# Modulation groups 6 to 9 accumulated on VectorE amid the convolution, and the low parts of three convolution tiles formed by an adding DMA

## What was changed

The chunks of groups 6 to 9 are no longer TensorE's; VectorE's accumulated part now begins at group 6. Its 72 steps (56 before) are laid out anew: ten among the taps of the convolution (`LATE_IN`), two after it, the others amid the output, pooling and attention stages, with four new ones in `plan` between the first value tile and the first query tile. The set of four groups 12 to 15 becomes two sets of two, and the sets with the modulation of the second and third norm are turned inside the last tile ahead of them (`last_tile`, `update_steps`). The early ring has four slots in place of five. The low parts of tiles 5, 7 and 9 are made without VectorE: ScalarE writes the negated, rounded weights into `w_lo`, and a DMA that adds puts the weights on top, issued by GpSimd between the eighth and the ninth of the 16 spreading DMAs. Three of the tap matrices move to other places in memory. The diff, without a hunk that only moves two functions up:

```diff
--- before.py
+++ after.py
@@ -80,11 +80,11 @@
 
 def plan():
 
-    items = [("pick_h",), ("sk", 0), ("own_h",), ("sv", 0), ("late_sum", 3), ("sq", 0), ("late_turn", 8), ("split", 2), ("sq", 1), ("br", 0), ("scores", 0), ("late", 2)]
+    items = [("pick_h",), ("sk", 0), ("own_h",), ("sv", 0), ("late", 4), ("late_sum", 5), ("sq", 0), ("late_turn", 9), ("split", 2), ("sq", 1), ("br", 0), ("scores", 0), ("late", 2)]
     fill = [("br", 1), ("br", 2), ("br", 3), ("rg", 0), ("rg", 1), ("rg", 2)]
     for g in range(GROUPS - 1):
         items += [("split", 2 * g + 3), ("late", 2), ("sk", g + 1), ("late", 2), ("after", g), fill[2 * g], ("attend", g)]
-        items += [("split", 2 * g + 4), ("late", 2), ("sv", g + 1), fill[2 * g + 1], ("late_sum", 4 + g), ("scores", g + 1), ("late_turn", 9 + g)]
+        items += [("split", 2 * g + 4), ("late", 2), ("sv", g + 1), fill[2 * g + 1], ("late_sum", 6 + g), ("scores", g + 1), ("late_turn", 10 + g)]
         items += [("late", 2)] if g < 2 else []
     items += [("rope",), ("gain2",), ("split", 9), ("rk", 0), ("after", 3), ("rq", 0), ("attend", 3), ("gates", "br")]
     items += [("split", 10), ("rk", 1), ("rq", 1), ("rg", 3), ("ret_scores", 0), ("split", 11), ("rk", 2), ("psb", 0), ("ret_scores", 1)]
@@ -209,17 +209,23 @@
 N_FIRST = MOD_CHUNKS * FIRST_GROUPS
 FIRST_RING = 8
 CHUNK_RING = 3
-EARLY_RING = 5
-
-
-MOD_SETS = ((0, 1), (1, 1), (2, 1), (3, 1), (4, 2), (6, 4), (10, 2), (12, 4), (16, 2), (18, 2), (20, 2), (22, 2))
+EARLY_RING = 4
+
+
+MOD_SETS = ((0, 1), (1, 1), (2, 1), (3, 1), (4, 2), (6, 4), (10, 2), (12, 2), (14, 2), (16, 2), (18, 2), (20, 2), (22, 2))
 MAX_SET = 4
-M_CONV_GATE, M_POOL_NORM, M_POOL_GATE, M_MIX_NORM = (i + 1 for i in range(4, 8))
-
-
-LATE_GROUP = 10
+M_CONV_GATE, M_POOL_NORM, M_POOL_GATE, M_MIX_NORM = (i + 1 for i in (4, 5, 6, 8))
+
+
+LATE_GROUP = 6
 N_EARLY = MOD_CHUNKS * LATE_GROUP
 N_LATE = N_CHUNKS - N_EARLY
+
+
+DMA_LOW = (N_CONV + 5, N_CONV + 7, N_CONV + 9)
+
+
+LATE_IN = ((7, 10, 13), (7, 10, 13), (8, 11), (8, 11))
 
 
 def reads_of(g):
@@ -304,9 +310,6 @@
         g_lo = blocks(place("g_lo", var + 16 * K, 4096, F32R), T)
         v = var + 32 * K
         mod_chunk = place("mod_chunk", v, CHUNK_RING * 2 * MOD_G, F32)[:, :].rearrange("p (s k c) -> p s k c", s=CHUNK_RING, k=2)
-        early_chunk = [mod_chunk[:, i] for i in range(CHUNK_RING)]
-        early_chunk += [place(f"early_chunk_{i}", var + (92 + 4 * i) * K, 2 * MOD_G, F32)[:, :].rearrange("p (k c) -> p k c", k=2)
-                        for i in range(EARLY_RING - CHUNK_RING)]
         csil = blocks(place("csil", v + 12 * K, KB * PAD_W, F32), PAD_W)
         one_col = place("one_col", v + 14 * K, PAD_W, F32)
         c2_silu = place("c2_silu", v + 14 * K + 256, KB, F32)
@@ -319,6 +322,7 @@
         gs_flat = place("gs_sb", v1 + 16 * K, 4096, F32)
         gs_sb = blocks(gs_flat, T)
         first_chunk = [t[:, :].rearrange("p (s k c) -> p s k c", s=4, k=2) for t in (y_flat, gs_flat)]
+        early_chunk = [first_chunk[1][:, i] for i in range(EARLY_RING)]
         sa = blocks(place("sa", v1 + 32 * K, 2048, F32), T)
         sq = blocks(place("sq", v1 + 40 * K, 2048, F32), T)
 
@@ -328,7 +332,7 @@
         spread = place("spread", spread_at, 8 * SPREAD_W, F32)[:, :].rearrange("p (m g t) -> p m g t", m=2, g=4)
         quad_at = [spread_at + 32 * SPREAD_W + 512 * QUADS * k for k in range(5)]
         assert quad_at[-1] + 512 * QUADS <= v
-        quad_at += [v + 16 * K, v + 18 * K, v1 + 48 * K + 4 * (N_OWN_CONST + TB * OWN + 8)]
+        quad_at += [v1 + 40 * K, v1 + 42 * K, v1 + 48 * K + 4 * (N_OWN_CONST + TB * OWN + 8)]
         quad = [place(f"quad_{k}", o, 128 * QUADS, F32)[:, :].rearrange("p (i g c) -> p i g c", i=QUADS, g=4) for k, o in enumerate(quad_at)]
         PW = T + 2 * POOL_PAD
         vpad = place("vpad", v1, 2 * PW, F32)[:, :].rearrange("p (m t) -> p m t", m=2)
@@ -417,6 +421,7 @@
         first_in = [sem(f"first_chunk_loaded_{i}") for i in range(FIRST_RING)]
         chunk_in = [sem(f"mod_chunk_loaded_{i}") for i in range(EARLY_RING)]
         late_in = [sem(f"late_chunk_loaded_{i}") for i in range(CHUNK_RING)]
+        w_negated, lo_added = sem("w_negated"), sem("w_lo_added")
         w_hi_done, w_lo_done = sem("w_hi_done"), sem("w_lo_done")
         tile_done = sem("tile_done")
         half_ready = sem("half_ready")
@@ -477,6 +482,7 @@
         SHIFT = {0: (0, 0), 2: (1, 0), 3: (2, 0)}
         GAIN = {0: "norm_g", 2: "norm_g", 3: "g_norm1"}
         GAIN_AT = {0: 0, 2: 8, 3: 0}
+        NORM_SET = {2: M_POOL_NORM - 1, 3: M_MIX_NORM - 1}
         NORM_NO = {0: 0, 2: 1, 3: 2}
         FILL = {0: 0, 1: 1, 2: 2, 3: 4}
         GATE = {"conv": (0, 2), "pool": (1, 2)}
@@ -497,7 +503,11 @@
 
         def split_done(engine, n):
 
-            engine.wait_ge(w_lo_done, n + 1)
+            if n in DMA_LOW:
+                engine.wait_ge(w_hi_done, n + 1)
+                engine.wait_ge(lo_added, 16 * (DMA_LOW.index(n) + 1))
+            else:
+                engine.wait_ge(w_lo_done, n + 1 - len([i for i in DMA_LOW if i < n]))
 
         def first_slot(c):
 
@@ -586,11 +596,7 @@
             def load_chunk(c):
 
                 slot = (c - N_FIRST) % EARLY_RING
-                if c >= N_FIRST + EARLY_RING:
-
-                    sp.wait_ge(mod_read, c - EARLY_RING + 1)
-                else:
-                    sp.wait_ge(mods_ready, FIRST_GROUPS)
+                sp.wait_ge(mod_read, c - EARLY_RING + 1)
                 sp.dma_start(early_chunk[slot], mod_stream[c // MOD_CHUNKS, c % MOD_CHUNKS]).then_inc(chunk_in[slot], 16)
 
             load(2)
@@ -613,6 +619,9 @@
 
             pool.wait_ge(const_in_s, 16)
             for k in range(KB):
+                if k == 5:
+
+                    pool.wait_ge(sq_used, KB)
                 dw = c_stage[:, C_QDW + 4 * QUADS * k:C_QDW + 4 * QUADS * (k + 1)].rearrange("p (i g) -> p i g", g=4)
                 nc.gpsimd.tensor_tensor(quad[k], c_stage[:, C_QEYE:C_QEYE + 32].unsqueeze(1).unsqueeze(1).broadcast_to([P, QUADS, 4, 32]),
                                         dw.unsqueeze(3).broadcast_to([P, QUADS, 4, 32]), ALU.mult).then_inc(quads_built, 1)
@@ -626,21 +635,31 @@
                     pool.wait_ge(quads_built, KB)
                 else:
                     pool.wait_ge(pe_taps_done, 2 * j)
-                for s, g in SPREAD_ORDER:
+                for i, (s, g) in enumerate(SPREAD_ORDER):
+                    if i == 8 and j:
+                        n = N_CONV + 2 * j + 3
+                        pool.wait_ge(w_negated, j)
+                        pool.dma_start(w_lo[:, n % 2].bitcast(F32), w_raw[:, n % 2], accum_op=ALU.add).then_inc(lo_added, 16)
                     t = FIRST_PE_TAP + s
                     pool.dma_start(spread[32 * s:32 * s + 32, :, g, :], ypad[32 * g:32 * g + 32, :, t:t + SPREAD_W]).then_inc(y_spread, 16)
 
+            late_loaded = [0]
+
+            def load_late(n):
+
+                for l in range(late_loaded[0], late_loaded[0] + n):
+                    c, slot = N_EARLY + l, (N_EARLY + l - N_FIRST) % CHUNK_RING
+                    if l >= CHUNK_RING:
+
+                        pool.wait_ge(late_step, l - CHUNK_RING + 1)
+                    pool.dma_start(mod_chunk[:, slot], mod_stream[c // MOD_CHUNKS, c % MOD_CHUNKS]).then_inc(late_in[slot], 16)
+                late_loaded[0] += n
+
+            pool.wait_ge(mods_ready, FIRST_GROUPS)
+            load_late(CHUNK_RING)
             for j in range(4):
                 spread_y(j)
-
-            for c in range(N_EARLY, N_CHUNKS):
-                slot = (c - N_FIRST) % CHUNK_RING
-                if c >= N_EARLY + CHUNK_RING:
-
-                    pool.wait_ge(late_step, c - CHUNK_RING - N_EARLY + 1)
-                else:
-                    pool.wait_ge(mod_read, N_EARLY)
-                pool.dma_start(mod_chunk[:, slot], mod_stream[c // MOD_CHUNKS, c % MOD_CHUNKS]).then_inc(late_in[slot], 16)
+                load_late(len(LATE_IN[j]) if j < 3 else N_LATE - late_loaded[0])
 
         @block.tensor
         def _(pe):
@@ -732,6 +751,8 @@
                         for k in range(KB):
                             three(last_out(n, h)[m], w_hi[:, n % 2, k, c], w_lo[:, n % 2, k, c], src_hi[:, k, HALF[h]], src_lo[:, k, HALF[h]],
                                   k == 0, k == KB - 1, (tile_done if h and m else half_ready) if k == KB - 1 else None)
+                        if h == 0 and m == 1:
+                            mod_turn(NORM_SET[u])
                         if h == 1 and m == 0:
                             stat_of_half(u, n, 0)
 
@@ -827,7 +848,8 @@
                                             skip_group_check=True)
                 last.then_inc(mod_summed, 1)
 
-            LATE_AT = {(N_POOL + 2, 1): (mod_turn, 6), (N_POOL + 5, 1): (late_sum, 1), (N_POOL + 7, 3): (late_sum, 2)}
+            LATE_AT = {(N_CONV + 8, 0): (late_sum, 0), (N_CONV_OUT + 2, 3): (late_sum, 1),
```

(52 more changed lines are left out.)

## What the kernel has to compute

```python
# layer 0 (convolution) and layer 1 (pooling)
h = _rms(x, norm_g[i]) * (1 + sc) + sh        # sh, sc, gt from silu(c) @ w_mod[i] + b_mod[i]
x = x + gt * mixer(h)

def _conv_mixer(h, w_in, dw, db, ln_g, ln_b, w_out):
    a, b, g = jnp.split(h @ w_in, 3, axis=-1)
    y = a * jax.nn.sigmoid(b)
    y = depthwise_conv(y, dw, width=31) + db
    y = jax.nn.silu(_layernorm(y, ln_g, ln_b)) * jax.nn.silu(g)
    return y @ w_out

def _pool_mixer(h, w_in, w_grp, scale, w_out):
    v, g = jnp.split(h @ w_in, 2, axis=-1)
    pooled = window_means_of_four_widths(v) - v
    y = grouped_product(pooled, w_grp) * scale
    return (y * jax.nn.silu(g)) @ w_out

# second block: shift1, scale1, gate1, shift2, scale2, gate2 = silu(c_2) @ w_ada + b_ada
# attention and retention on the normalized, modulated x, then a feed-forward layer
```

## The kernel as it stood

| | before |
|---|---|
| median of 3 runs | 811.91 us (811.03 to 812.93) |
| the profiled execution | 811.16 us |
| its span, slowest of 8 cores | 809.4 us (the others 804.8 to 809.0) |
| TensorE busy | 773.9 us, 96% |
| VectorE busy | 442.4 us, 55% |
| ScalarE busy | 242.1 us, 30% |
| GpSimd busy | 73.0 us, 9% |
| bytes moved by DMA | 191.82 MB, 237 GB/s |
| chain that ended last | PE 80%, DMA 7%, DVE 6%, ACT 3% |

### Its profile

One profiled execution on the slowest core, in us unless ns is written; L12 is line 12 of the kernel. 1 busy time (PEld: TensorE's weight loads), 2 busy tenths in 40 slices (PEclk: granted clock), 3 DMA queues, 4 the chain that ended last, 5 costly groups with the idle time before them and its releaser, 6 DMA issues.

```text
span 809.4 us, 11682 instructions; the slowest of 8 cores (804.8 to 809.4 us)
## 1 busy us (share of the span) xinstructions
PE 773.9 (96%) x4968; PEld 582.8 (72%) x4968; DVE 442.4 (55%) x614; ACT 242.1 (30%) x332; POOL 73.0 (9%) x135
## 2 busy tenths in 40 slices
PE   2999999999999999999999999999999999999985
PEld 1576565665778888787899789888887787666643
DVE  2448595958787789956688554628235230220001
ACT  3325122132662542424335131423231013121101
POOL 4004042240001000110010011101000000000000
PEclk9999999999999999999999999999999999999998
DMA  8989895936126334684472999897756899999993
GB/s 234 301 284 279 270 246 209 253 91 199 52 104 239 126 124 140 205 266 150 160 282 71 329 331 304 265 320 242 221 212 209 279 323 337 340 338 345 333 333 134
DMA packets 36387, 191.82 MB, mean 237 GB/s; under 512 B 4720, under 2 KB 4976, under 8 KB 21104
## 3 DMA queue, kind: packets, MB, share of 16 engines
q1 hardware_dynamic: 24768, 151.82, 56.6%
q0 software_dynamic: 11136, 37.95, 14.9%
q10 hardware_dynamic: 432, 1.31, 0.4%
HBM read 182.21 MB, written 0.26 MB: 225 GB/s over the span
## 4 chain that ended last, share of the span: by engine, by line
PE 80%; DMA 7%; DVE 6%; ACT 3%; issue 2%; POOL 1%; SPq 0%; DVEq 0%; ACTq 0%
PE ps L1050 15%; PE ps L692 13%; PE ps L649 9%; PE ps L651 8%; PE ps L650 8%; PE ps L701 7%; DMA w_raw<-w_stream 4%; PE at_ps L931 3%; DMA spread<-ypad 2%; PE at_ps L789 2%; PE at_ps L1210 2%; ACT w_hi L1307 1%; PE at_ps L1142 1%; PE at_ps L756 1%; PE at_ps L1017 1%
## 5 line engine op out<-in xcount | busy, mean ns | idle before, releaser
L649 PE MATMUL ps<-h_hi,w_hi 128*128 128x512 f32 (+1 forms) x304 | 113.9, 375 | 2.7 <-DVE h_lo L1839 1.7
L651 PE MATMUL ps<-h_hi,w_lo 128*128 128x512 f32 (+1 forms) x304 | 110.1, 362 | 0.0
L650 PE MATMUL ps<-h_lo,w_hi 128*128 128x512 f32 (+1 forms) x304 | 109.9, 362 | 0.0
L692 PE MATMUL ps<-h_hi,w_hi 128*128 128x512 f32 x240 | 95.9, 400 | 0.0
L692 PE MATMUL ps<-h_lo,w_hi 128*128 128x512 f32 x240 | 93.7, 390 | 0.0
L1050 PE MATMUL ps<-w_raw,h_own 128*64 128x256 f32 x736 | 84.1, 382 | 0.8 <-DVE h_own L2112 0.8
L1707 DVE TENSOR_TENSOR w_lo<-w_raw,w_hi 128x2048 fp32r<-128x2048 f32 x28 | 64.1, 2288 | 21.2 <-ACT w_hi L1307 21.2
L1918 DVE SCALAR_TENSOR_TENSOR y_sb<-ypad,cols,y_sb 128x512 f32<-128x512 f32 x112 | 75.2, 745 | 0.4 <-ACT y_sb L1453 0.4
L1050 PEld LDWEIGHTS ps<-w_raw,h_own 128*64 128x64 f32 x736 | 51.0, 137 | 28.5 <-issue 2.8
L649 PEld LDWEIGHTS ps<-h_hi,w_hi 128*128 128x128 f32 x304 | 57.3, 188 | 16.2 <-issue 5.4
L1783 DVE SCALAR_TENSOR_TENSOR mod_acc<-mod_chunk,c_silu,mod_acc 128x1024 f32<-128x1024 f32 x42 | 53.9, 1282 | 23.9 <-DMA mod_chunk<-mod_stream 22.2
(11 more groups left out here) (272 smaller groups left out, 1214.0 us busy)
## 6 DMA issues: line engine op xcount, KB each, us to landing
w_raw<-w_stream SPq DMA_DIRECT2D x119, 1024.0 KB, 11.0
mod_chunk<-mod_stream POOLq DMA_DIRECT2D x56, 512.0 KB, 6.7
spread<-ypad POOLq DMA_DIRECT2D x64, 131.0 KB, 5.8
mod_chunk<-mod_stream SPq DMA_DIRECT2D x15, 512.0 KB, 8.0
early_chunk<-mod_stream SPq DMA_DIRECT2D x9, 512.0 KB, 8.5
y_sb<-mod_stream SPq DMA_DIRECT2D x8, 512.0 KB, 11.6
gs_sb<-mod_stream SPq DMA_DIRECT2D x8, 512.0 KB, 16.5
w_raw<-w_stream SPq DMA_DIRECT2D x6, 512.0 KB, 17.1
```

The lines of the kernel that those rows point to most:

```text
L649: nc.tensor.matmul(out_ap, a_hi, b_hi, start=start, stop=False, skip_group_check=True)
L650: nc.tensor.matmul(out_ap, a_hi, b_lo, start=False, stop=False, skip_group_check=True)
L651: last = nc.tensor.matmul(out_ap, a_lo, b_hi, start=False, stop=stop, skip_group_check=True)
L692: nc.tensor.matmul(ps[:, bank, m, :], w_hi[:, slot, k, c], part[:, k, :], start=k == 0 and part is src_hi, stop=False, skip_group_check=True)
```

## A guess before measuring

TensorE was taken to bound the kernel where the change acts. The terms, -7.5 + 10.9 + 3, summed to +6.4 us; the forecast was 817.5 us, between 811.5 and 823, with slower at 0.72.

## Measured

Slower: a run takes 0.83% more time than it did.

| | before | after |
|---|---|---|
| median of 10 runs | 811.63 us (810.64 to 814.77) | 819.09 us (817.38 to 820.02) |
| ratio | 1 | 1.0083, 95% interval 1.0069 to 1.0098 |
| the profiled execution | 811.16 us | 816.90 us |
| its span | 809.4 us | 815.1 us |
| TensorE busy | 773.9 us | 767.3 us |

The account below looks back on a forecast made before the run.

Parts of the forecast that it names:

- The stall at the start of the attention: Attention start: TensorE waits for VectorE's last four steps, the fourth chunk landing 6.7 us or more after its request; +10.9 us.
- The gain in the convolution: Convolution: sixteen chunks of 0.57 us leave TensorE, 9.1 us, less two sums of 0.64 and a turn of 0.3; net -7.5 us.
- Bursts ahead of the grouped product: Before the grouped product: bursts of four steps against three slots cost perhaps 2 us more.
- the norms: Second and third norm: both now wait for their modulation, about 1 us more.
- The first spread of the shifted copies of `y`: Ahead of the taps: a shorter first spread, assumed only in the way to the other side, at 810.0 us.
- The forecast's case for the other side: Fourth chunk lands at once, smaller waits hidden: 6.3 stall against 7.5 gain, shorter first spread, 810.0 us; over 0.2% faster 0.15.
- The DMA for the low parts: Convolution: VectorE loses three splits that don't end last; each adding transfer has over a tile of time before its read.
- The stream of weights: End of the kernel: the stream of weights that fills it moves with TensorE; no size given.

## Review

### Why the prediction was right, and which of its steps missed

The forecast was 817.5 us, slower, and the time was 819.1 us against 811.6 for the kernel before. The main cause it named is the measured one: at the start of the attention VectorE must do four more steps of modulation before TensorE may go on, the ring of chunks has three slots, and the fourth chunk is requested only after the first of the four steps. TensorE waited 10.4 us there, and the kernel lost 7.5 us in all.

- **The stall at the start of the attention.** Forecast +10.9 us, with the chunk landing 6.7 us or more after its request. Counted in the same way, from the statistics of the third norm to the first query tile, it was 10.1 us (34.56 against 24.46), and the chunk landed in 5.62 us. VectorE stood only 3.17 us of that, for two more steps ran meanwhile. With one of the four steps done earlier, so that only three are left against three slots, the time was 813.9 us in place of 819.1, and TensorE still waited 7.1 us at the sum: the greater part of the wait is VectorE's own work ahead of the sum (this core's columns, the copy of the value tile and the steps), the smaller part the late chunk. With the sum alone moved, by three tiles, the time was 816.4 us: the chunk then held VectorE's take of a query tile, and through it TensorE. With both, the time was 810.9 us. So about 8.2 us of the kernel's time hung on where these four steps and their sum stand (this last kernel ran on another chip, so the difference is rough), and neither edit alone gives them back: the moved step brought 5.2 us, the moved sum 2.7.
- **What the forecast left out there.** In its wait TensorE's granted clock fell, 0.57 of full speed as a mean and 0.50, the lower of its two levels, for most of it, and the 32 matmuls behind it took 6.15 us where the next 32 took 3.60. The stage as a whole cost 12.6 us, the 10.1 and 2.5 for this tile. With the wait filled by matmuls whose result nobody reads, the tile took 3.60 us on six of eight cores and 5.29 on the slowest two, where the clock still fell after waits of 2.1 and 2.7 us; the time was 816.8 us, 2.3 us less, but the intervals overlap. So the clock's cost is shown in the tile and stays open in the median.
- **The gain in the convolution: the term was mis-sized.** Sixteen chunks at 0.57 us, less two sums and a turn, made -7.5 us. One sum falls into the convolution, and a turn leaves it, so that this stage alone was forecast at 8.8 us; it gained 12.15 us. The 0.57 us is what a chunk's eight matmuls take in the chain. A chunk also cuts the stream of 128x512 matmuls in two. A tile with four chunks ran from 99.71 to 113.79 us, 14.08 us, and takes 7.48 + 3.63 = 11.11 us without them: 0.74 us each; the next one, 14.07 against 10.88, gives 0.80. The timeline before shows about where the other 0.2 us lie (start us, us, what):

```profile
105.57 0.39 PE L692 MATMUL ps<-h_hi,w_hi 128*128 128x512 f32 x1
105.79 0.39 PE L692 MATMUL ps<-h_lo,w_hi 128*128 128x512 f32 x1
106.11 0.64 PE L789 MATMUL at_ps<-early_chunk,csil 128*32 128x256 f32 x8
106.68 0.50 PE L692 MATMUL ps<-h_hi,w_hi 128*128 128x512 f32 x1
107.02 0.39 PE L692 MATMUL ps<-h_lo,w_hi 128*128 128x512 f32 x1
107.25 0.39 PE L692 MATMUL ps<-h_hi,w_hi 128*128 128x512 f32 x1
```

  Starts of the wide matmuls are 0.23 us apart; the last one ahead of the chunk holds the engine for 0.32 us and the first one behind it for 0.34. The Trainium skill, page "TensorEngine Tiling (Array Packing)", section Key Properties, says that changing the tiling mode drains TensorE. A chunk's matmuls are 32 columns wide and the tile's 128, and the 0.1 us on either side agree with it, though no run here separates this from another cause. So a chunk's price is read from a tile with it and one without it, not from the chunk's own row.
- **Bursts ahead of the grouped product, and the norms.** Forecast +2 and +1 us. The stages from the sums behind the convolution to the third norm cost 0.7 + 5.3 = 6.0 us. At the grouped product itself TensorE had no wait for a sum; the waits are one of 1.1 us at a sum in a tile of the pooling and one of 2.5 us at the sum amid the pooling output, where again four steps met three slots. With three and three steps there, on top of both edits at the attention, that wait is gone from the profile, and one execution took 807.3 us, without an interval. The medians of the stage over the cores are 151.4 us before, 156.5 in the changed kernel and 154.1 with this edit. The other 2.4 us of the six are about what one more sum and two more turns come to by their rows, 0.64 us and twice 0.76. The forecast had a turn at 0.3 us; ahead of the first query tile of the kernel before, one took 0.32 + 0.44 us. The changed norms were not separated.
- **The first spread of the shifted copies of `y`.** The forecast's case for the other side had these DMAs done sooner. It was longer, 17.22 us against 16.57, and the first tap matmuls began 1.67 us later, most of which (1.2 us) was already there at 24 us. Other cores of the kernel before took up to 17.93 us for the same spread, so one execution of each does not show whether the change made this.
- **The DMA for the low parts.** The forecast had neither VectorE's three splits nor the adding DMAs end last. With VectorE's three splits back and the adding DMA gone the kernel took 818.6 us against 819.1: no difference that the runs can tell.
- **The stream of weights.** The forecast had it move with TensorE. It did so only in part. In the feed-forward layer the changed kernel was 8.05 us behind; at the last DMA that TensorE waits for it was 5.74 us behind. The stream took back 2.3 us, and TensorE's waits for weights were 4.7 us in all against 6.6; it is read so, that the stream went on filling free slots while TensorE was late, but no run shows it.

The errors were of opposite sign. In the profiles the convolution gained 3.4 us more than forecast and the stream took back 2.3; the stage with the stall cost 1.7 us more (the stall 0.8 less, the lowered clock 2.5), the start 1.7, and the pooling stages 1.7 more than the 3 us and the added sum and turns (1.2) forecast for them. The spans differ by 5.7 us against a sum of 6.4, the medians by 7.5. The stated 817.5 us were 0.8 under that sum. The total was met better than its terms, and that is partly luck.

### What to carry to other kernels

Count the steps against the slots. A consumer in a fixed order with a ring of n slots can do n steps at once; the step n + 1 waits until the slot that its first step freed is filled again. That cost 3.17 us here, about the 5.62 of the landing less the two steps that ran meanwhile. And look at all that stands ahead of an instruction that another engine waits for: three steps with no chunk late still left a wait of 7.1 us. Moving the instruction that waits does not help while the engine that feeds it is held; look first for what else stands behind the late transfer in that engine's order. And price a small job amid a stream of large matmuls by a tile with it and one without it: the 0.57 us of its row were 0.74 and 0.80 here.

### What the runs showed of the hardware

At the start of the attention a chunk of 512 KB landed in 5.4 us (median) where one load of weights was issued in the same 14 us, and in 12.7 us where six loads of 1 MB were, on another queue. The Trainium skill, page "DMA: Bandwidth & Descriptors", section Queues, rings and completion order, has each DMA engine take turns between the queue rows that have work. By this, loads on one queue slow a chunk on another while both are under way, and the two medians agree.

TensorE's granted clock was 1.00 behind waits of 0.8 us and fell on every core within waits of 9.3 to 11.4 us. Behind waits of about 2 to 3 us it went either way: it fell behind some of 2.1, 2.2 and 2.7 us and stayed at 1.00 behind others of 2.2, 2.3 and 2.5. A DMA that adds 1 MB into memory on the chip landed in 8.1 us (median of three). The spreading DMAs, on the same queue, took 7.4 us each (median) in the kernel with these adding DMAs and 3.2 in the one without them, and 5.8 in the kernel before, which issued no other DMA on this queue between them; why 5.8 and not 3.2 stays open.
